# Sums of squares of q and k as split single-pass products, and six places for TensorE's side jobs

### What is the reference?

```python
h = rms_norm(x, norm1_g) * (1 + scale1) + shift1          # 1536 tokens x 1024
z = h @ w_in                                              # 1024 -> 2560 columns
q, k, v, ca, cg = jnp.split(z, ...)                       # 512 columns each
q = rms_norm(q.reshape(B, L, 8, 64), q_norm_g)            # mean of q*q over each head's 64 columns
k = rms_norm(k.reshape(B, L, 8, 64), k_norm_g)
# then: conv module on ca * sigmoid(cg) (31 taps per channel, per-group LayerNorm, swish),
# neighbourhood attention on q, k, v, output projection, and a routed MoE of 16 experts
```

### Which lines change?

For seven of the eight q and k tiles (all but the last k tile) the sum of squares is made from two parts. ScalarE writes the squares twice, chunk by chunk: once rounded to the matmul's single-pass type (sq_hi), once whole (sqz). VectorE subtracts the one from the other (sq_lo, in the place of sqz) behind the first three taps of its step. TensorE multiplies a rounded copy of the matrix of ones by both, in two single passes, in place of one product of full fp32 operands. The side jobs of a step now have six places, in the middle and at the end of each chunk, instead of three at the ends; the three "ss" jobs go to the middle of chunk 1, its end and the middle of chunk 2. sq_hi lies where a part of the attention's bias (bias_p) is loaded to, so this load moves from step 16 to the step after the last tile. Cut to its core:

```diff
 def in_parts(jobs, s):
-    per = -(-len(jobs[s]) // NCH)
-    if s == NZ - 1:
-        return [jobs[s][:1], jobs[s][1:], []]
-    return [jobs[s][per * n:per * (n + 1)] for n in range(NCH)]
+    todo = jobs[s]
+    if s >= NZ:
+        counts = [len(todo), 0, 0, 0, 0, 0]
+    elif s == NZ - 1:
+        counts = [0, 1, 1, 1, 0, 0]
+    elif todo and todo[0][0] == "ss":
+        counts = [0, 0, 1, 1, 2, 2]
+    elif len(todo) > NCH:
+        counts = [0, 1, 1, 1, 1, 2]
+    else:
+        counts = [0, 1, 0, 1, 0, 1]
+    return [todo[sum(counts[:i]):sum(counts[:i + 1])] for i in range(2 * NCH)]
...
 # SyncE
                     if s == LAST + 1:
+                        sp.wait_ge(side_done, index[("ss", LAST_QK - 1, NCH - 1)] + 1)
+                        for h in range(2):
+                            sp.dma_start(bias_p[:, h], ...).then_inc(bias_first, 16)
...
 # TensorE, side(job)
                     elif kind == "ss":
-                        pe.wait_ge(z_act, sum(acts[:j + 1]))
-                        mm = pe.matmul(bank, ones64[:, :], sqz[:, j % 2, chunk(n)], start=True, stop=True)
+                        if j == LAST_QK:
+                            ...
+                        else:
+                            pe.wait_ge(sq_lo_ready, NCH * qk_before(j) + n + 1)
+                            pe.matmul(bank, ones_r[:, :], sq_hi[:, chunk(n)], start=True, stop=False)
+                            mm = pe.matmul(bank, ones_r[:, :], sq_lo[:, j % 2, chunk(n)], start=False, stop=True)
...
 # TensorE, a step
-                            for k in range(KD):
+                            for k in range(KD // 2):
+                                z_part(s, n, k)
+                        for job in todo[2 * n]:
+                            side(job)
+                        if s < NZ:
+                            for k in range(KD // 2, KD):
                                 mm = z_part(s, n, k)
...
-                        for job in todo[n]:
+                        for job in todo[2 * n + 1]:
                             side(job)
...
 # ScalarE, evacuate(s)
-                        act.activation(sqz[:, s % 2, :], prods, ACT.Square)
+                        if s == LAST_QK:
+                            act.activation(sqz[:, s % 2, :], prods, ACT.Square)
+                        else:
+                            for n in range(NCH):
+                                square = psZ[:, 3 * (s % 2) + n, :]
+                                act.activation(sq_hi[:, chunk(n)], square, ACT.Square)
+                                act.activation(sqz[:, s % 2, chunk(n)], square, ACT.Square).then_inc(sq_ready, 1)
...
 # VectorE, behind the taps of a step's first part (three of its eight)
+                        if part == 0 and s >= 1 and Z_TILES[min(s, NZ) - 1][0] in "qk" and s - 1 < LAST_QK:
+                            for n in range(NCH):
+                                dve.wait_ge(sq_ready, NCH * qk_before(s - 1) + n + 1)
+                                dve.tensor_tensor(sq_lo[:, (s - 1) % 2, chunk(n)], sqz[:, (s - 1) % 2, chunk(n)],
+                                                  sq_hi[:, chunk(n)].bitcast(F32), ALU.subtract).then_inc(sq_lo_ready, 1)
```

More of the change, by code:

```diff
@@ L273, in front @@
     qk_r, qk_out, v_out = sem("qk_rstd"), sem("qk_out"), sem("v_out")
+    sq_ready, sq_lo_ready = sem("square_ready"), sem("square_lo")
     stored = [sem(f"z_stored{i}") for i in range(3)]
@@ L283, in gated_by, with qk_before @@
         return sum(dves[:Z_TILES.index(("value", j)) + 1])
+    def qk_before(j):
+        return sum(1 for kind, _ in Z_TILES[:j] if kind in "qk")
+    LAST_QK = Z_TILES.index(("k", 3))
     s_act = [1 if job[0] in ("var", "ss") else 0 for _, job in flat]
@@ L309, in front @@
         cs = sb(c, "cs", [P, KD, P // CG])
+        with ExitStack() as c0:
+            sq_hi = sb(c0, "sq_hi", [P, TOKENS], F32R)
         ada_b2 = sb(c, "ada_b2", [P, MODS, GC])
@@ L318, in front @@
         AW = TOKENS + 2 * PAD
+        with ExitStack() as c0:
+            sq_lo = sb(c0, "sq_lo", [P, 2, TOKENS], F32R)
         shared = sb(c, "shared", [P, (4 * AR + 1) * D])
@@ L321, in front @@
         cent64 = sb(c, "cent64", [P, P])
+        ones_r = sb(c, "ones_r", [P, P], F32R)
         def view(at, *dims):
@@ L489, in _ @@
                     if s == LAST + 1:
+                        sp.wait_ge(side_done, index[("ss", LAST_QK - 1, NCH - 1)] + 1)
+                        for h in range(2):
+                            sp.dma_start(bias_p[:, h], A["bias"][h][:, :, 0:ROW_SETS[1][5]]).then_inc(bias_first, 16)
                         for j in range(2):
@@ L523, in _ @@
                         for h in range(2):
-                            sp.dma_start(bias_p[:, h], A["bias"][h][:, :, 0:ROW_SETS[1][5]]).then_inc(bias_first, 16)
                             sp.dma_start(bias_s[:, h], A["bias"][h][:, :, ROW_SETS[1][5]:BIAS_COLS]).then_inc(bias_first, 16)
@@ L624, in side @@
                     elif kind == "ss":
-                        pe.wait_ge(z_act, sum(acts[:j + 1]))
-                        mm = pe.matmul(bank, ones64[:, :], sqz[:, j % 2, chunk(n)], start=True, stop=True)
+                        if j == LAST_QK:
+                            pe.wait_ge(z_act, sum(acts[:j + 1]))
+                            mm = pe.matmul(bank, ones64[:, :], sqz[:, j % 2, chunk(n)], start=True, stop=True)
+                        else:
+                            pe.wait_ge(sq_lo_ready, NCH * qk_before(j) + n + 1)
+                            pe.matmul(bank, ones_r[:, :], sq_hi[:, chunk(n)], start=True, stop=False)
+                            mm = pe.matmul(bank, ones_r[:, :], sq_lo[:, j % 2, chunk(n)], start=False, stop=True)
                     else:
@@ L829, in _ @@
                         split_hi(act, s + 1)
+                    if s == Z_TILES.index(("q", 0)):
+                        act.wait_ge(ada_row, MODS + ROWS)
+                        act.activation(ones_r[:, :], ones64[:, :], ACT.Copy)
                     if s in FIRST_TAP:
@@ L841, in _ @@
                         if kind == "ss":
-                            before = sum(1 for k, _ in Z_TILES[:j] if k in "qk")
+                            before = qk_before(j)
                             if before:
```

### What did one profiled run look like?

The page is one execution under the profiler, slowest core; times in us unless marked ns, Lnnn a source line. Parts: engine busy times, 40 slices in busy tenths (PEclk is TensorE's granted clock), DMA queues, the critical chain, the costliest instruction groups (busy, mean ns, idle before and its releaser), DMA issues.

```text
span 3174.2 us, 49405 instructions
## 1 busy us (share of the span) xinstructions
PE 3117.6 (98%) x19002; PEld 2799.1 (88%) x19002; DVE 2304.2 (73%) x3555; ACT 1907.7 (60%) x3129; POOL 187.8 (6%) x191
## 2 busy tenths in 40 slices
PE   7999999998999999999999999999999999999998
PEld 5777766787999999999999999999999999999997
DVE  6789848458777767777777777777777776777775
ACT  6244478444666666656666666666666666665664
POOL 0000000001010101010101001010101010101000
PEclk9999999999999999999999999999999999999999
DMA  9321266437575747575766666675757574757562
GB/s 345 126 77 57 79 218 224 146 112 282 200 283 199 284 183 289 212 281 211 257 232 258 231 246 241 237 259 212 262 199 282 199 286 185 288 213 282 208 250 93
DMA packets 140941, 692.78 MB, mean 218 GB/s; under 512 B 11040, under 2 KB 48432, under 8 KB 116912
## 3 DMA queue, kind: packets, MB, share of 16 engines
q1 hardware_dynamic: 131680, 663.55, 56.1%
q0 software_dynamic: 8128, 25.17, 3.2%
q10 hardware_dynamic: 912, 1.00, 0.2%
HBM read 650.35 MB, written 39.34 MB: 217 GB/s over the span
## 4 chain that ended last, share of the span: by engine, by line
PE 76%; DVE 1%; DMA 0%; issue 0%; POOL 0%; ACT 0%; POOLq 0%; DVEq 0%
PE psG L1902 35%; PE psG L1904 16%; PE psY L1921 5%; PE psY L1924 5%; PE psY L1922 5%; PE psY L1923 5%; PE psY L1925 5%; DVE idxu L1362 0%; DVE affT L1365 0%; DVE vals L1359 0%; DMA xg<-xhat_d,iall 0%; PE psY L1840 0%; POOL out L1967 0%; DVE yp L2173 0%; DVE ye L2167 0%
## 5 line engine op out<-in xcount | busy, mean ns | idle before, releaser
L1902 PE MATMUL psG<-xe,w_gu_hi_part 128*128 128x384 f32 x5632 | 1617.2, 358 | 0.0
L1904 PE MATMUL psG<-xe,w_gu_lo_part 128*128 128x192 f32 x5632 | 1410.3, 250 | 0.0
L1904 PEld LDWEIGHTS psG<-xe,w_gu_lo_part 128*128 128x128 f32 x5632 | 1074.7, 191 | 13.1
L1902 PEld LDWEIGHTS psG<-xe,w_gu_hi_part 128*128 128x128 f32 x5632 | 1057.4, 188 | 13.8 <-DVE xe L2233 0.4
L2148 DVE TENSOR_TENSOR w_gu_lo_part<-raw_gu,w_gu_hi_part 128x1024 fp32r<-128x1024 f32 x704 | 859.9, 1223 | 119.3 <-ACT w_gu_hi_part L2026 119.3
L2026 ACT ACTIVATE w_gu_hi_part<-raw_gu 128x1024 fp32r<-128x1024 f32 x704 | 739.4, 1053 | 9.9 <-DMA raw_gu<-in_w_gu 9.9
L2054 ACT ACTIVATE low<-psG 128x384 f32<-128x384 f32 x352 | 172.8, 491 | 690.6 <-PE psG L1904 690.6
L2183 DVE TENSOR_TENSOR gu<-psG,low 128x384 f32<-128x384 f32 x352 | 195.9, 557 | 489.2 <-ACT low L2054 486.4
L2153 DVE TENSOR_TENSOR w_dn_lo_part<-raw_dn,w_dn_hi_part 128x1024 fp32r<-128x1024 f32 x352 | 431.0, 1224 | 1.6 <-ACT w_dn_hi_part L2037 1.3
L2037 ACT ACTIVATE w_dn_hi_part<-raw_dn 128x1024 fp32r<-128x1024 f32 x352 | 368.0, 1045 | 3.6 <-PE psY L1925 3.6
L1921 PE MATMUL psY<-w_dn_hi_part,hs 128*128 128x512 f32 x704 | 282.6, 401 | 0.0
(11 more groups left out here) (230 smaller groups left out, 3040.5 us busy)
## 6 DMA issues: line engine op xcount, KB each, us to landing
raw_gu<-in_w_gu SPq DMA_DIRECT2D x176, 2048.0 KB, 8.3
raw_dn<-in_w_down SPq DMA_DIRECT2D x176, 1024.0 KB, 9.3
shared<-in_ada_w SPq DMA_DIRECT2D x8, 2048.0 KB, 8.8
w_raw<-in_w_in SPq DMA_DIRECT2D x20, 512.0 KB, 5.3
bias<-in_bias SPq DMA_DIRECT2D x6, 1536.0 KB, 14.7
shared<-in_ada_pairs SPq DMA_DIRECT2D x4, 2048.0 KB, 16.5
qk_d<-shared SPq DMA_DIRECT2D x8, 768.0 KB, 3.8
qk<-qk_d SPq DMA_DIRECT2D x8, 768.0 KB, 7.3
```

What stands on the lines that cost most here:

```text
L1902: pe.matmul(bank[:, 0:2 * CAP], wh, xe[:, k, :, :].rearrange("p a b -> p (a b)"), start=(k == 0), stop=False, skip_group_check=True)
L1904: mm = pe.matmul(bank[:, 0:CAP], wl, xe[:, k, 0, :], start=False, stop=(k == KD - 1), skip_group_check=True)
```

### How fast was the old version?

| what | value |
|---|---|
| median of three executions | 3176.0 us (3175.85 to 3176.63) |
| the profiled execution's own time | 3175.94 us |
| its span in the trace | 3174.2 us |
| TensorE busy | 3117.6 us, 98% of the span |
| VectorE busy | 2304.2 us, 73% |
| ScalarE busy | 1907.7 us, 60% |
| TensorE busy from 150 to 430 us, in 14 stretches of 20 us | 20.00 us of each |
| VectorE busy in the same stretches | 2.60 to 19.75 us of 20 |

### What was predicted before the run?

The prediction took TensorE to bound the kernel where the change acts. 57 us of new waiting against 9 us won gave +48 us, with perhaps 1 or 2 us for the bias load: 3225 us, range 3205 to 3240.

### Did it help?

New time over old: 1.020, so slower.

The kernel takes 3239.5 us after the change (median of four executions, 3238.62 to 3240.39) against 3176.3 us before: 63.2 us more, a ratio of 1.020 with a 95% interval of 1.0188 to 1.0212. That is 14.5 us over the predicted time and 0.5 us inside the upper end of the range.

A forecast was written before the change was run, and what follows sets the result against it.

The forecast's parts named there:

- TensorE bounds this stage, so what it waits for is lost in full.: From 150 to 430 us TensorE shows no idle time; whatever it newly waits for is lost, what it no longer computes won.
- The products get shorter, 21 times 0.41 us, 9 us won.: Sum-of-squares product of 7 tiles and 3 chunks: two single passes cost 0.46 us instead of 0.87, about 9 us won.
- The low part comes too late, because the split of the next weights and three taps stand ahead of it: 5.6 and 13 us in steps 5 and 16, 57 us in all.: TensorE's wait for VectorE's low part of the squares: 5.6 us in step 5, 13 in step 16, 57 in all.
- The sum of waiting and shorter products gives +48 us.: Whole kernel: 57 us of new waiting against 9 us won makes it 48 us slower.
- The late bias load adds 1 or 2 us.: Start of the attention: the later bias load may add 1 or 2 us.

### Why was the prediction right in its direction and its waits, and 14.5 us short?

The main cause of the 63.2 us: TensorE, which showed no idle time from 150 to 430 us before, now stops once in each of seven steps until VectorE has written the low part of the squares, 56.5 us in all by the trace. With the old fp32 product put back and the subtractions left out, and the squares still written twice, the six places and the late bias load kept, the kernel took 3178.2 us against 3175.9 before.

- *TensorE bounds this stage, so what it waits for is lost in full.* Right. The stage's delay was carried to the end: the experts start 63.2 us later and take the same time.
- *The products get shorter, 21 times 0.41 us, 9 us won.* Right by the rows: two single passes take 0.46 us where the fp32 product took 0.87. It is small beside the rest, and no run shows it by itself.
- *The low part comes too late, because the split of the next weights and three taps stand ahead of it: 5.6 and 13 us in steps 5 and 16, 57 us in all.* Right: 5.1 and 12.9 us, and 56.5 in all; the taps of step 5 began 1.4 us later than before, where about 2 had been allowed. With the subtractions put ahead of the three taps the waits shrank to 23.7 us, and the kernel took 3205.4 us. So the taps are 32.8 us of the waiting. The other 23.7 are, by the traces and not by a run, ScalarE's order (it squares, copies and in some steps takes Exp before it splits the weights that VectorE needs first) and VectorE's lag with the taps of the step before.
- *The sum of waiting and shorter products gives +48 us.* This is the step that failed: a term was missing. After six of the seven waits TensorE did not come back at full speed. Its passes followed every 0.43 us instead of 0.23 for 8 to 14 passes, at a granted clock of 0.53 in the window behind the wait of step 5. The 59 slow passes cost about 0.2 us each, 12 us. With six of the waits filled by products without use the clock stayed at 1.00 from 60 to 500 us and the kernel took 3228.3 us, 11.2 us less. The prediction took a wait at its length only. That the time still lies inside the range, 0.5 us from its upper end, is luck: nothing in the sum spoke for more than about 3226 us.
- *The late bias load adds 1 or 2 us.* About right: VectorE's first work of the attention starts 4.35 us after the throw-away products with which TensorE ends the stage have started, instead of 2.83, held by that load, 1.5 us more.

The terms together: 56.5 + 12 + 1.5 - 8.6 = 61.4 of the 63.2 us measured. Some 1.1 of the last 2 us lie in the counting: the profile lets a wait begin 0.39 us after the start of the pass ahead of it, where another pass would have started after 0.23, so each of the seven waits holds TensorE about 0.16 us longer than its row says. The rest has not been traced to a cause.

The Trainium skill, "TensorE: Matmul & The Clock Gate", section "What's actually happening", describes a gate that lets half of the clock's pulses through after idleness and all of them once the engine has been busy, 1.2 and 2.4 GHz. This trace agrees: 0.43 us a pass behind a wait, 0.23 us later, and 0.53 as the granted clock. The same page of the Trainium skill, section "Wait — 56ns, not 53.3ns?", gives 426.7 ns for 512 columns at the low level, which the trace bears out, and 215.7 ns at the full one, where the passes here stand 227 ns apart; for this kernel the measured spacing decides.

### What carries over to other kernels?

On an engine that is never idle, place a job by the time at which its last operand is ready, and work that out on the producer's own program: here each product saved 0.41 us, and the first of each three waited up to 12.9 us, because its operand stood on VectorE behind three convolution taps and a weight split that did not concern it. Count a wait of TensorE at more than its length: add what the passes behind it lose at the low clock, 1.7 to 2.9 us for each of the six long waits here.

### What did the runs show of the hardware that was not expected?

Short waits already had their price. With VectorE's subtractions put ahead of the taps, the passes after a wait of 2.30 us came every 0.43 us for 8 passes at once. After a wait of 2.69 us TensorE took up its work at full speed, and only behind five passes, 1.3 us later, did the clock fall to half, for some 10 passes. After a wait of 1.62 us the passes soon followed every 0.23 us, and the clock stayed at 1.00. The price did not grow with the wait: in the changed kernel 8 slow passes followed the wait of 12.9 us, and 14 that of 10.9 us.

```profile
179.62 0.63 PE L619 MATMUL psZ<-h_hi,w_hi 128*128 128x512 f32 x1
180.05 0.63 PE L620 MATMUL psZ<-h_lo,w_hi 128*128 128x512 f32 x1
...
438.09 0.39 PE L619 MATMUL psZ<-h_hi,w_hi 128*128 128x512 f32 x1
438.32 0.39 PE L620 MATMUL psZ<-h_lo,w_hi 128*128 128x512 f32 x1
```

These rows are from TensorE's timeline of that run: the first two behind the wait of 2.30 us, the last two behind that of 1.62 us. The granted clock (PEclk) behind the waits of 2.69, 2.30 and 1.62 us is in its windows:

```profile
365.10:366.40 1.30, 1.27 (x6) 1.09 (x7) 1.30 (x3) 0.49 (x1) 0.00 (x0) 1.00 0.00 0
366.40:369.80 3.40, 3.40 (x10) 2.66 (x9) 3.36 (x2) 1.48 (x2) 0.00 (x0) 0.51 0.00 0
178.70:182.10 3.40, 3.40 (x8) 2.75 (x9) 3.37 (x4) 1.97 (x2) 0.00 (x0) 0.50 0.94 246
437.50:441.00 3.50, 3.46 (x15) 2.90 (x16) 1.10 (x2) 1.97 (x2) 0.00 (x0) 1.00 0.00 0
```
